# A ninth place in the ring of gathered experts

### Which function is being tuned?

```python
def expert_block(args):          # 128 tokens, 8 heads x 16 chosen experts each
    xc, ic, gc = args
    u = jnp.take(u_tab, ic, axis=0)
    h = jnp.einsum("cd,ced->ce", xc, u)
    a = gc.astype(xc.dtype) * jax.nn.gelu(h, approximate=False)
    return jnp.einsum("ce,ced->cd", a, jnp.take(v_tab, ic, axis=0))
```

### What was edited?

The ring gets a ninth place. A gather's place is counted through the whole layer instead of within a unit, and the second layer begins at place 5 (counted from 0), so that its first places aren't those that the late biases and output weights lie in. The memory map is shifted for it: the position biases and the output weights of the attention lie in other places of the ring, in keeping with the order in which those come free, and everything behind the ring moves up. In the first unit the gathers of places 8 and 9 wait for the end of the convolution, whose buffers lie where the ninth place is.

```diff
-RING = 8
-RING_GROUPS = RING // GROUP
+RING = 9
+FIRST_PLACE = (0, 5)
...
+def place(unit, e):
+
+    return (unit % UNITS * TOPK + e + FIRST_PLACE[unit // UNITS]) % RING
+
+
+def arrival(unit, e):
+
+    earlier = (UNITS * TOPK - place(unit, e) + RING - 1) // RING if unit >= UNITS else 0
+    return 16 * (earlier + (unit % UNITS * TOPK + e) // RING + 1)
...
-        arena = sb("arena", [P, 30720])
+        arena = sb("arena", [P, 32128])
...
         ring = at(16, RING, 2 * D)
-        pqT = at(16416, 2, 4, P)
-        diag = at(17440, RING, P)
-        w4 = at(18464, KC, 512)
+        pqT = at(18464, 2, 4, P)
+        diag = at(19488, RING, P)
+        w4 = at(20640, KC, 512)
...
-        bias2 = (at(0, HEADS2, BIAS2), at(12304, HEADS2, BIAS2))
-        wo2 = (at(4112, KC, 512), at(8208, KC, 512))
+        bias2 = (at(8224, HEADS2, BIAS2), at(4112, HEADS2, BIAS2))
+        wo2 = (at(14352, KC, 512), at(16, KC, 512))
...
-            sp.wait_ge(landed[RING - 1], 32 * UNITS)
+            sp.wait_ge(landed[place(UNITS - 1, TOPK - 1)], arrival(UNITS - 1, TOPK - 1))
...
-                        if unit == UNITS and g == RING_GROUPS - 1:
+                        if unit == UNITS and g == 3:
                             pool.wait_ge(max2_done, 2 * HEADS2)
-                        if unit == 0 and 0 < g < RING_GROUPS:
+                        if unit == 0 and 0 < g < 4:
                             pool.wait_ge(late_done, g)
+                        if unit == 0 and g == 4:
+                            pool.wait_ge(conv_done, 3)
                         for e in range(g * GROUP, (g + 1) * GROUP):
                             pool.wait_ge(ring_free, unit * TOPK + e + 1)
                             pool.sem_inc(pool_waited, 1)
-                            pool.indirect_dma_start(ring[:, e % RING], None, A["peer_uv"],
+                            pool.indirect_dma_start(ring[:, place(unit, e)], None, A["peer_uv"],
                                                     bass.IndirectOffsetOnAxis(ap=expert[:, unit % 2, e:e + 1], axis=0))\
-                                .then_inc(landed[e % RING], 16)
+                                .then_inc(landed[place(unit, e)], 16)
...
-            pool.wait_ge(landed[RING - 2], 32 * UNITS)
+            pool.wait_ge(landed[place(UNITS - 1, TOPK - 2)], arrival(UNITS - 1, TOPK - 2))
...
-                        nc.scalar.activation(diag[:, e % RING], ident, ACT.Copy, scale=coef[:, b, e:e + 1]).then_inc(diag_done, 1)
+                        nc.scalar.activation(diag[:, place(unit, e)], ident, ACT.Copy, scale=coef[:, b, e:e + 1]).then_inc(diag_done, 1)
...
-                            last = mm(ps[t][:, s * 512:(s + 1) * 512], diag[:, e % RING],
-                                      ring[:, e % RING, D + s * 512:D + (s + 1) * 512],
+                            last = mm(ps[t][:, s * 512:(s + 1) * 512], diag[:, place(unit, e)],
+                                      ring[:, place(unit, e), D + s * 512:D + (s + 1) * 512],
...
-                        dve.wait_ge(landed[e % RING], 16 * (unit * (TOPK // RING) + e // RING + 1))
-                        last = nc.vector.tensor_tensor_reduce(out=ring[:, e % RING, 0:D], in0=xn[:, v // PEER_HEADS],
-                                                              in1=ring[:, e % RING, 0:D], scale=1.0, scalar=0.0,
+                        dve.wait_ge(landed[place(unit, e)], arrival(unit, e))
+                        last = nc.vector.tensor_tensor_reduce(out=ring[:, place(unit, e), 0:D], in0=xn[:, v // PEER_HEADS],
+                                                              in1=ring[:, place(unit, e), 0:D], scale=1.0, scalar=0.0,
```

More of the change, by code:

```diff
@@ L247, in build @@
         cu = at(17424, 4, SEQ + 2)
[L248 to L251, removed]
+        cacc = at(24992, 4, SEQ)
+        gate_c1 = at(26880, 4, P)
+        cacc1 = at(27392, 4, P)
+        cT = at(27904, KC, SEQ)
         ring = at(16, RING, 2 * D)
-        pqT = at(16416, 2, 4, P)
-        diag = at(17440, RING, P)
-        w4 = at(18464, KC, 512)
-        scores = at(24320, TILES, 2 * PEER_HEADS, NKEYS)
@@ L258, in build @@
[L258 to L274, removed]
+        pqT = at(18464, 2, 4, P)
+        diag = at(19488, RING, P)
+        w4 = at(20640, KC, 512)
+        scores = at(25856, TILES, 2 * PEER_HEADS, NKEYS)
+        cand = at(24736, TOPK * TOPK)
+        onehot = at(24992, 2, TOPK, TOPK)
+        gate_diag = at(24992, SINGLES * GROUP, P)
+        top_v = at(25504, 2, TOPK)
+        top_i = at(25536, 2, TOPK).bitcast(U32)
@@ L275, in build @@
+        sel_v = at(25568, TOPK)
+        sel_p = at(25584, TOPK).bitcast(U32)
+        sel_i = at(25600, TOPK).bitcast(U32)
+        sel_j = at(25616, TOPK).bitcast(U32)
+        key_ij = at(25632, 2, TOPK)
+        expert = at(25664, 2, TOPK).bitcast(U32)
+        gate_e = at(25696, TOPK)
+        gate = at(25712, 2, TOPK)
+        dot = at(25744, 2, TOPK)
+        act_e = at(25776, 2, TOPK)
+        coef = at(25808, 2, TOPK)
+        SUBK = 30080
         subk = at(SUBK, 16, NKEYS)
         BIAS2 = SEQ + 1
-        bias2 = (at(0, HEADS2, BIAS2), at(12304, HEADS2, BIAS2))
@@ L279, in build @@
-        wo2 = (at(4112, KC, 512), at(8208, KC, 512))
[L280 to L286, removed]
+        bias2 = (at(8224, HEADS2, BIAS2), at(4112, HEADS2, BIAS2))
+        wo2 = (at(14352, KC, 512), at(16, KC, 512))
+        w1 = at(25856, KC, 256)
+        qT = at(20640, KC, SEQ)
+        kT2 = at(22688, 2, SEQ)
@@ L289, in build @@
+        v2 = at(23200, TILES, 256)
+        probT2 = at(23712, 2, 4 * P)
+        prob2 = at(27904, 3, 2, BIAS2)
+        zeros = at(29952, P)
         x_loaded = [sem(f"x_loaded{t}") for t in range(TILES)]
@@ L753, in mix_single @@
                     act.wait_ge(ring_free, unit * TOPK + e + 1)
-                    nc.scalar.activation(diag[:, e % RING], gate_diag[:, e - (TOPK - SINGLES * GROUP)], ACT.Copy, scale=act_e[:, b, e:e + 1])\
+                    nc.scalar.activation(diag[:, place(unit, e)], gate_diag[:, e - (TOPK - SINGLES * GROUP)], ACT.Copy, scale=act_e[:, b, e:e + 1])\
                         .then_inc(diag_done, 1)
```

### Where does the old version spend its time?

One profiled execution on the slowest core, in us unless ns is written; L12 is line 12 of the kernel. 1 busy time (PEld: TensorE's weight loads), 2 busy tenths in 40 slices (PEclk: granted clock), 3 DMA queues, 4 the chain that ended last, 5 costly groups with the idle time before them and its releaser, 6 DMA issues.

```text
span 1865.9 us, 19366 instructions
## 1 busy us (share of the span) xinstructions
PE 1634.6 (88%) x6412; PEld 962.6 (52%) x6412; DVE 1053.7 (56%) x2710; ACT 555.3 (30%) x1673; POOL 633.0 (34%) x532
## 2 busy tenths in 40 slices
PE   9999999999998888888888789899798898877776
PEld 7888886976443444443443246554343444422232
DVE  4112202137656766666776654766676677676664
ACT  1111000102424333333334333433334333333332
POOL 1000000003444444344444430244445444455552
PEclk9999999999999999999999999999999999999999
DMA  9445338527999999999999995899999999999997
GB/s 255 129 120 164 103 136 301 184 91 299 391 415 422 421 421 421 417 417 417 416 416 394 422 374 209 336 387 403 419 420 421 421 422 411 422 422 421 397 422 299
DMA packets 153072, 642.57 MB, mean 344 GB/s; under 512 B 9987, under 2 KB 50067, under 8 KB 87180
## 3 DMA queue, kind: packets, MB, share of 16 engines
q0 software_dynamic: 74976, 540.92, 70.6%
q1 hardware_dynamic: 77996, 100.42, 16.2%
HBM read 640.19 MB, written 1.11 MB: 344 GB/s over the span
## 4 chain that ended last, share of the span: by engine, by line
PE 43%; DMA 35%; DVE 9%; issue 7%; ACT 4%; POOL 3%; DVEq 0%; POOLq 0%; SPq 0%; ACTq 0%
DMA arena<-in_peer_uv,arena 34%; PE ps L1247 15%; PE ps L882 7%; DVE arena L1727 4%; PE ps L905 4%; POOL arena L585 3%; PE ps L868 2%; PE ps L1124 2%; PE ps L930 2%; PE ps L857 2%; ACT arena L737 1%; PE ps L1181 1%; ACT arena L732 1%; PE ps L1088 1%; PE ps L1080 1%
## 5 line engine op out<-in xcount | busy, mean ns | idle before, releaser
L1247 PE MATMUL ps<-arena 128*128 128x512 f32 x2048 | 967.2, 618 | 206.9 <-ACT arena L737 205.8
L585 POOL DMA_INDIRECT arena<-in_peer_uv,arena x512 | 621.3, 1213 | 1017.3 <-PE ps L1247 578.5
L1727 DVE CUSTOM_DVE_ANT_0 arena<-xn,arena 128x1024 f32<-128x1024 f32 x512 | 622.2, 1225 | 370.9 <-DMA arena<-in_peer_uv,arena 359.7
L1247 PEld LDWEIGHTS ps<-arena 128*128 128x128 f32 x2048 | 381.2, 195 | 734.9 <-issue 395.8
L727 ACT ACTIVATE arena<-arena 128x2 f32<-128x2 f32 x252 | 51.3, 203 | 803.1 <-DVE arena L1727 802.9
L737 ACT ACTIVATE arena<-const,arena 128x128 f32<-128x128 f32 x504 | 174.7, 394 | 8.2
L732 ACT ACTIVATE arena<-arena 128x1 f32<-128x1 f32 x504 | 121.3, 288 | 8.2
L882 PE MATMUL ps<-hT,wbuf 128*128 128x256 f32 x512 | 111.5, 379 | 1.0 <-DMA wbuf<-in_w_in 1.0
L882 PEld LDWEIGHTS ps<-hT,wbuf 128*128 128x128 f32 x512 | 96.9, 190 | 14.6 <-issue 1.4
L1124 PEld LDWEIGHTS ps<-hT,wbuf 128*128 128x128 f32 x736 | 89.2, 192 | 21.1 <-issue 21.1
L1124 PE MATMUL ps<-hT,wbuf 128*128 128x128 f32 x736 | 89.4, 275 | 0.0
(11 more groups left out here) (206 smaller groups left out, 1260.3 us busy)
## 6 DMA issues: line engine op xcount, KB each, us to landing
wbuf<-in_w_in SPq DMA_DIRECT2D x36, 512.0 KB, 6.7
wbuf<-in_w_in SPq DMA_DIRECT2D x7, 2048.0 KB, 8.8
wbuf<-in_peer_w_q SPq DMA_DIRECT2D x6, 2048.0 KB, 21.1
arena<-in_peer_uv,arena POOLq DMA_INDIRECT x512, 12.5
wbuf<-in_conv_w_in SPq DMA_DIRECT2D x3, 2048.0 KB, 7.9
arena<-in_conv_w_in SPq DMA_DIRECT2D x3, 2048.0 KB, 17.7
wbuf<-in_attn_w_qkv SPq DMA_DIRECT2D x3, 2048.0 KB, 27.9
arena<-in_attn_w_o SPq DMA_DIRECT2D x3, 2048.0 KB, 14.5
```

The source lines that it names most:

```text
L585: pool.indirect_dma_start(ring[:, e % RING], None, A["peer_uv"], bass.IndirectOffsetOnAxis(ap=expert[:, unit % 2, e:e + 1], axis=0))\
L1247: last = mm(ps[t][:, s * 512:(s + 1) * 512], diag[:, e % RING], ring[:, e % RING, D + s * 512:D + (s + 1) * 512], start=False, stop=False, ...
L1727: last = nc.vector.tensor_tensor_reduce(out=ring[:, e % RING, 0:D], in0=xn[:, v // PEER_HEADS], in1=ring[:, e % RING, 0:D], scale=1.0, sca ...
```

### How fast was the old version?

| what | before |
|---|---|
| time, median of 3 runs | 1870.12 us (1869.31 to 1871.71) |
| time of the profiled execution | 1867.69 us |
| its span | 1865.9 us |
| TensorE busy | 1634.6 us (88%) |
| VectorE busy | 1053.7 us (56%) |
| GpSimd busy | 633.0 us (34%) |
| ScalarE busy | 555.3 us (30%) |
| moved by DMA | 642.57 MB, 540.92 MB of it by the gathers' queue |
| the gathers' share of the chain that ended last | 34% |

### Faster or slower?

About level: a run takes 0.15% less time than it did.

| | before | after |
|---|---|---|
| time, median of 20 runs | 1871.26 us (1868.17 to 1875.81) | 1869.17 us (1866.1 to 1871.29) |
| ratio to before | | 0.9985, 95% interval 0.9979 to 0.9991 |
| time of the profiled execution | 1867.69 us | 1869.67 us |
| its span | 1865.9 us | 1867.9 us |
| TensorE busy | 1634.6 us | 1630.2 us |

The change takes 2.1 us off the median.

The account below looks back on a forecast made before the run. Transfers were taken to set the pace from a layer's first gather to its last. Dips gave back 2.2 + 2.2 + 2.2 + 1.0 + 2.0 = 9.6 us, less 2 us: 1862.5 us, range 1858.0 to 1868.0.

Parts of the forecast that it names:

- The late dips: Rate falls at 1010, 1575 and 1755 us, read as lost transfer time; a ninth place gives back 2.2, 1.0 and 2.0 us.
- the sum: Gain from all the dips, over both layers' gathers: 2.2 + 2.2 + 2.2 + 1.0 + 2.0 = 9.6 us.
- The 2 us taken off: Deducted because indices may hold back the ninth gather at a unit's start, and slow GpSimd may issue late at 1010 and 1755 us.
- The starts: Early stretches of each layer, dips at 495 and 1205 to 1270 us, where TensorE sets the pace: about 2.2 us each.
- one release: TensorE freeing one place in a paced stretch: each 1.72 us, a little over 2 us with query products; about 2.2 us back.
- The strongest way to a longer time: Second layer's weight loads pushed back 2.5 us at two places where TensorE waits, indices eating the gain: about 1874 us; slower 0.06.

### Why was the prediction wrong?

**The result.** The change was forecast to save 7.6 us of 1870.12 (1862.5 us, at most 1868). It saved 2.1 us: 1869.17 against 1871.26 us, ratio 0.9985 (0.9979 to 0.9991), an outcome within 0.2%, to which the prediction gave 0.17.

**The main cause.** The late dips of the transfer rate were no lost time. The prediction took the mean rate of all 16 DMA engines: 314 GB/s over 10 us instead of 422 was read as 2.6 us lost. But a gather's dot starts only when the last of the 16 marks with which the engines report it is there, and one of them is late: in the first layer's gather 252 of the kernel before, fifteen marks stand within 1.7 us and the last comes 1.5 us behind them, and the dot starts 0.02 us after that last one. So in a dip the faster engines have run out of places and wait, while the late one works on and sets the pace: across the dip at 1012 us the late mark's distance from the next shrinks from 3.5 to 1.5 us. (That it is always the same engine is inferred from the marks; the trace has no row for a single DMA engine.) A ninth place lets the fifteen run further ahead (the last mark is then 4.0 and 4.9 us late in two traces), the mean rate rises to 422 GB/s in the dip, and the dots come no sooner; at the end of the layer the fifteen are done and the DMA share is 0.06, one engine of sixteen, for 3 us. What shows that nothing was lost is the time from the 61st to the last dot of the first layer: 508.04 us with seven places in use, 507.2 to 508.2 in four traces with eight, 507.4 to 508.5 in three with nine. In the second layer, from the 45th dot to the last, it was 534.98, 533.3 to 535.3 and 533.7 to 535.4 us.

**The step that failed** is the one from "the rate falls for 10 us" to "the transfers lose 2 us there", for the three late dips (1010, 1575 and 1755 us). They carried 2.2 + 1.0 + 2.0 = 5.2 of the sum's 9.6 us and gave back nothing that the settled stretches show. (The last of them was listed with 2.2 us lost and summed as 2.0, a slip too small to matter.) The 2 us taken off for late indices and a slow GpSimd did not cover that, and GpSimd was not slow with the ninth place: in the two windows where it had been busy for 7.26 and 8.48 of 10 us, it was busy for 4.97 and 3.74.

**The starts: right in kind, not in size.** The prediction held that TensorE sets the pace near the start of each layer and that one more place is worth one release there, 2.2 us. Of the three traces of before, the first has a second layer that starts 4 us early; against the other two, the first 36 dots of the first layer took 93.6 instead of 97.1 us (means of two), 3.5 us less, and the first 32 of the second 79.8 instead of 81.7, 1.9 us less, where 2.2 us each were forecast. Together 5.4 us, against 4.4. (Over all four traces with eight places in use and all three with nine it is 3.7 and 3.2 us, so the two sizes are rough.) From seven to eight places the starts gave 4.8 and 3.4 us, so a release of 2.2 us was too small a measure.

**What came back.** Two items were not in the sum. From the second layer's first gather to its first dots it takes 26.3 us instead of 25.2; and from the 33rd dot of that layer to its last 572.1 instead of 570.6 us (means of two traces, 571.91 and 572.32 against 571.03 and 570.19). Together 2.6 us. Both are there with eight and seven places in use too (26.5 and 26.0 us; 571.84 and 572.17 us), so the ninth place is not what brings them. That the new map or the order of the places does is not shown: these two traces of before ran on another chip than those with seven and eight places in use, and with the new map and eight places the kernel took 1872.01 us beside 1871.89 of before, with room for about 2 us either way. With 0.5 us of later first gather and 0.4 us of the first layer's remainder the other way, the stretches sum to 5.4 + 0.4 - 2.6 - 0.5 = 2.7 us, the difference of the mean spans but for rounding (1867.1 against 1869.7 us). The medians say 2.1.

**The other side.** The strongest way to a longer time, weight loads pushed back until TensorE waits for them, did not happen: in the traces of before and after, TensorE waits for no weight load between 1165 and 1330 us, the second layer's start, and from the last dot of the first layer to the first gather of the second it takes 70.4 us in all eight traces, whatever the number of places.

**The cross-check.** With the same map and only eight places in use the kernel took 1872.01 us, the time of before (ratio 0.9999, 0.9989 to 1.001), and with the ninth in use 1869.59 us: the gain is the ninth place's. With seven it took 1882.17 us (ratio 1.0048, 1.0034 to 1.0062), and most of the loss, 4.8 + 3.4 us, lay in the two starts. What makes the one engine late isn't known: with 3072 more instructions in TensorE's queue, and so 12 more loads of instructions, which were suspected of holding it back by 0.95 us each, the kernel took 1869.87 us.

### What carries over to other kernels?

Before a dip in the transfer rate is priced, ask what the consumer waits for. Where each transfer is spread over many engines and counted by all of them, as here, the last one sets the pace, and a dip in the mean rate may only be the others' rest; look at the spacing of the consumer's work across the dip, which here was unchanged (101.1 us for the forty dots from the 201st on in the trace of before, with the dip, and 101.0 us in both of after, without it). More buffers then only lengthen the queue; here they paid where the consumer was the slower side for a while, at the start of a layer. And take a second trace of the kernel before: two stretches of the first one, from each layer's first gather to its first dots, were 1.7 and 4.0 us shorter than in the others.

### What did the runs show of the hardware that was not expected?

- One of the 16 marks of a gather came up to 7.2 us behind the middle one, and the most that it lagged grew with the ring: 3.4 us with seven places in use, 6.6 with eight, 7.2 with nine.
- TensorE's clock fell to its lower level for 6.8 us at the second tile's attention in seven of eight traces, after TensorE had waited 2.06 us for VectorE (1.07 us in the one trace without it). From first gather to first dots that goes with 25.2 instead of 21.2 us.
- A count on a semaphore that nobody waits for is cheap on TensorE: 3072 of them, in stretches where the gathers set the pace, left the time within the measurement (1869.87 against 1869.59 us).
